# Expert choice of head pairs in tiles 1 and 2: other places in the order of the steps

## The diff under test

In `plan(t)`, for tiles 1 to 3, the last 17 hops of `choice(2)` go at one hop a third instead of one every two thirds. The first 11 hops of `choice(4)` stand at thirds 25 to 35 instead of 40 to 60, its last 10 at thirds 68 to 86 instead of 62 to 80, and `choice(6)` begins at third 92 instead of 86. Tile 0 keeps its places. What is computed stays as it is. The branch is on `t`, so tile 3, which has no next tile to prepare, is changed too.

```diff
     steps += spaced(0, 0, 1, first_hops) + placed(0, 5, (0, ("sub_save", 1)))
-    steps += spaced(0, 6, 2, choice(2)[4:])
-    steps += spaced(0, 40, 2, choice(4)) + spaced(0, 86, 2, choice(6))
+    if t:
+        steps += spaced(0, 6, 1, choice(2)[4:]) + spaced(0, 25, 1, choice(4)[:11])
+        steps += spaced(0, 68, 2, choice(4)[11:]) + spaced(0, 92, 2, choice(6))
+    else:
+        steps += spaced(0, 6, 2, choice(2)[4:]) + spaced(0, 40, 2, choice(4)) + spaced(0, 86, 2, choice(6))
```

## What the kernel has to compute

```python
q = (hn @ w_peer_query).reshape(B, S, PEER_HEADS, 2, PEER_HALF_DIM)
sub_scores = jnp.einsum('bshpd,hpnd->bshpn', q, peer_sub_keys)
top_s, top_i = lax.top_k(sub_scores, 16)
cand_s = top_s[..., 0, :, None] + top_s[..., 1, None, :]          # 16 x 16 candidates
best_s, best_pos = lax.top_k(cand_s.reshape(B, S, 8, 256), 16)
expert_idx = jnp.take_along_axis(cand_i, best_pos, axis=-1)
gates = jax.nn.softmax(best_s, axis=-1)
a = jax.nn.gelu(jnp.einsum('thkd,td->thk', peer_u[expert_idx], xb))
y = jnp.einsum('thk,thkd->td', a * gates, peer_v[expert_idx])
```

## The kernel as it stood

| | before |
|---|---|
| median of 3 runs | 1729.72 us |
| profiled execution, its time / its span | 1730.79 us / 1729.0 us |
| busy: TensorE, VectorE, ScalarE, GpSimd | 75%, 74%, 39%, 60% |
| mean DMA rate over the span | 384 GB/s |
| moved by DMA | 663.62 MB, of it 536.94 MB gathered rows |
| chain that ended last | DMA 39%, TensorE 21%, GpSimd 13%, VectorE 11% |

### Its profile

How to read it: one execution, slowest core, us unless ns; L and a number is a source line. 1 busy time by engine, 2 the same in 40 slices (tenths; PEclk the granted TensorE clock), 3 DMA queues, 4 the chain that set the end, 5 groups by cost and what they waited for, 6 DMA issues and landing times.

```text
span 1729.0 us, 14754 instructions
## 1 busy us (share of the span) xinstructions
PE 1289.3 (75%) x3852; PEld 639.0 (37%) x3852; DVE 1278.5 (74%) x2688; ACT 679.2 (39%) x1926; POOL 1043.9 (60%) x1031
## 2 busy tenths in 40 slices
PE   7999797867868678987777687988777755555555
PEld 3445445533423234643433233653433321111111
DVE  1912789796657779978756787979665998988776
ACT  2322348643322346853422244964323232122112
POOL 0000467776656666777665666777655677777773
PEclk9999999999988898989889788998899988888877
DMA  9376999999999999999999999999999999999996
GB/s 339 110 242 227 372 378 409 408 409 409 409 409 409 408 407 404 377 407 409 409 409 409 409 410 409 391 382 409 409 410 410 409 403 409 409 410 409 409 410 276
DMA packets 189652, 663.62 MB, mean 384 GB/s; under 512 B 22145, under 2 KB 29697, under 8 KB 189313
## 3 DMA queue, kind: packets, MB, share of 16 engines
q0 software_dynamic: 147456, 536.94, 78.3%
q1 hardware_dynamic: 41536, 123.91, 19.1%
q10 hardware_dynamic: 576, 1.84, 0.3%
HBM read 660.50 MB, written 2.10 MB: 383 GB/s over the span
## 4 chain that ended last, share of the span: by engine, by line
DMA 39%; PE 21%; POOL 13%; DVE 11%; issue 8%; ACT 8%; SPq 0%; DVEq 0%; ACTq 0%; POOLq 0%
DMA ring<-in_peer_v,idx 24%; DMA ring<-in_peer_u,idx 14%; POOL ring L709 13%; PE acc L1670 5%; DVE ring L1320 4%; PE g L1477 4%; ACT arena L845 2%; DVE y L1337 2%; PE g L1452 2%; PE g L1464 2%; PE acc L1464 1%; PE tp L1395 1%; ACT ta L803 1%; PE g L1457 1%; PE g L1635 1%
## 5 line engine op out<-in xcount | busy, mean ns | idle before, releaser
L1670 PE MATMUL acc<-ring,diag 128*128 128x512 f32 x1024 | 599.7, 716 | 349.3 <-DMA ring<-in_peer_v,idx 320.7
L709 POOL DMA_INDIRECT ring<-in_peer_u,idx x512 | 511.8, 1000 | 372.6 <-DVE idx L1286 188.7
L709 POOL DMA_INDIRECT ring<-in_peer_v,idx x512 | 531.6, 1038 | 291.3 <-PE acc L1670 127.9
L1320 DVE CUSTOM_DVE_ANT_0 ring<-ring,g 128x1024 f32<-128x1024 f32 x500 | 603.7, 1215 | 67.0 <-DMA ring<-in_peer_u,idx 63.6
L1670 PEld LDWEIGHTS acc<-ring,diag 128*128 128x128 f32 x1024 | 202.8, 216 | 657.0 <-issue 601.2
L1337 DVE SCALAR_TENSOR_TENSOR y<-ring,weight,y 128x1024 f32<-128x1024 f32 x196 | 251.5, 1283 | 177.7 <-DMA ring<-in_peer_v,idx 160.4
L949 ACT ACTIVATE gelu_a<-a_all 128x2 f32<-128x2 f32 x256 | 51.6, 201 | 640.6 <-DVE a_all L1320 639.7
L1477 PE MATMUL g<-wring,ta 128*128 128x512 f32 x608 | 287.1, 615 | 8.7 <-ACT ta L860 5.9
L1477 PEld LDWEIGHTS g<-wring,ta 128*128 128x128 f32 x608 | 120.4, 200 | 163.7 <-issue 148.5
L845 ACT ACTIVATE arena<-ident,conv_wT 128x128 f32<-128x128 f32 x372 | 116.7, 388 | 41.3 <-PE tp L1602 40.9
L952 ACT ACTIVATE weight<-gate,gelu_a 128x1 f32<-128x1 f32 x512 | 123.0, 287 | 8.4
(11 more groups left out here) (230 smaller groups left out, 1143.1 us busy)
## 6 DMA issues: line engine op xcount, KB each, us to landing
wring<-in_w_peer_query SPq DMA_DIRECT2D x56, 512.0 KB, 6.9
wring<-in_w_mix_out SPq DMA_DIRECT2D x32, 512.0 KB, 7.3
wring<-in_w_mem_q SPq DMA_DIRECT2D x32, 512.0 KB, 7.1
wring<-in_w_mem_out SPq DMA_DIRECT2D x32, 512.0 KB, 7.2
wring<-in_w_in SPq DMA_DIRECT2D x26, 512.0 KB, 7.9
wring<-in_w_mem_kv SPq DMA_DIRECT2D x16, 512.0 KB, 5.1
ring<-in_peer_u,idx POOLq DMA_INDIRECT x512, 12.7
ring<-in_peer_v,idx POOLq DMA_INDIRECT x512, 12.7
```

The lines of the kernel that those rows point to most:

```text
L709: pool.indirect_dma_start(ring[:, number % RING, :], None, dram[table], bass.IndirectOffsetOnAxis(ap=idx[:, t % 2, s:s + 1], axis=0)) \
L1320: dve.tensor_tensor_reduce(out=ring[:, number % RING, :], in0=ring[:, number % RING, :], in1=row_of(t) if in_sbuf else g23, scale=1.0, sca ...
L1670: ins = pe.matmul(acc[:, b * 512:(b + 1) * 512], diag[:, n % DIAGS, :], ring[:, number % RING, b * 512:(b + 1) * 512], start=beat == 0, st ...
```

## Timing with the edit

New time over old: 1.0043, so close to no change.

The changed kernel takes 1735.38 us (median of 6 runs, 1732.53 to 1740.61), beside 1729.79 us for the kernel before (6 runs, 1725.66 to 1731.13). The ratio is 1.0043, with a 95% interval of 1.0031 to 1.0055: slower by 0.43%, about 7 us, and above the forecast range. (The means of the two sets lie 7.3 us apart, the medians 5.6 us.) The profiled execution took 1737.2 us, with a span of 1735.4 us against 1729.0 us.

The account below looks back on a forecast made before the run. DMA was taken to bound nearly the whole run; 3 us won back in the heads, less 1 us for the front, is 2 us, giving 1728 us, between 1719 and 1735 us.

Parts of the forecast that it names:

- the dips of its rate at the attention heads: Heads of tiles 1 and 2: DMA below 410 GB/s; all that can come back is 8.9 us, 0.5%.
- The front has 16 us idle on VectorE in 80: Thirteen more hops, estimated at 9 to 10 us, fit ahead of the heads; DMA may be pinched by about a microsecond.
- ScalarE limits the heads by freeing the ring's places late: In the heads, ScalarE makes the weights and diagonals that free the ring's places; most of the DMA loss stays.
- a third of the dip, 3 us: Heads of tiles 1 and 2: the part of the lost DMA time expected to come back, 3 us.
- The indices still come in time: Indices come before GpSimd wants them: the third choice is published near third 78 for a need near 87.
- The strongest way to the other side: Packed front starves DMA in both tiles: 4 us lost in each, nothing won, 1737 us; no chance of its own.
- "Slower": Whole kernel: the outcome of being slower by over 0.3%, chance 0.13.

Follow-up runs that it names:

- the late part alone: Kernel before with only the last ten hops of the third choice at thirds 68 to 86 and the fourth choice from third 92; 1728.47 us, ratio 0.9996.

## Looking back

### Why the prediction was wrong

Forecast was 1728 us, within 0.3% of before, for a change that moves VectorE's choice of experts away from the next tile's attention heads. Measured was 1735.4 us, 0.43% slower. The main cause is the eleven hops of the third choice (single steps of the choice of experts for one pair of heads) packed at one a third, thirds 25 to 35, just ahead of the attention heads. With the third choice so split but the second at its old pace the kernel took 1738.0 us, ratio 1.0044; with the quicker second choice alone 1728.2 us, ratio 0.9998; with the late part alone 1728.5 us, ratio 0.9996. The last of these differs from the first only in where the eleven hops stand. That their place costs the time is shown; the way from there to the lost DMA time is shown only in part.

- **DMA bounds the run, and at most 8.9 us can be won in the dips of its rate at the attention heads.** Right as a reading: in these two profiles the time is told by what DMA loses against 410 GB/s. Between 660 and 760 us and between 1060 and 1160 us this loss grew from 9.5 to 15.8 us, as much as the span grew. Nothing was won.
- **The front has 16 us idle on VectorE in 80, so about 10 us of hops fit, at about 1 us.** This is the step that failed. The front is the next tile's preparation, ahead of its attention heads. The idle time was summed over the whole of it, but eleven of the hops land on its last part. There, from 650 to 677 us, VectorE had only 3.4 us idle for hops that took about 10 us (0.9 us each, where 0.7 was reckoned), and afterwards it was busy 26.8 of 27 us. The front's own steps wait in the same order: the heads' first row maximum on VectorE came 5.7 us later in tile 1 and 8.0 us later in tile 2, some 2.6 of them carried over. ScalarE waited 8.6 us for dot products where it had waited 0.9, and DMA ran at 386 instead of 402 GB/s. The price was the whole loss, not 1 us: with the third choice split and the second at its old pace the ratio was 1.0044.
- **ScalarE limits the heads by freeing the ring's places late, so only a third of the dip, 3 us, comes back.** The 3 us did not come, and the reason was wrong in tile 1. From 680 to 740 us of the kernel before GpSimd hardly ever waited for a place (0.3 us in all): it issued gathers one after the other, 1.38 us apart, an estimate of 379 GB/s at 0.524 MB a gather, and the dip stood at 375 to 388 GB/s. That ScalarE is full in the heads was right, but so is VectorE. With VectorE relieved of all hops of the third choice in the heads (29.7 of 40 us busy) the eight row maxima took 38.6 us as before, with ScalarE at 38.7 of 40, and the time was 1728.2 us, ratio 0.9999. With three quarters of the diagonal matrices left out that ScalarE writes for the convolution (30.8 of 40 us busy) they took 38.7 us too, with VectorE at 39.8, ratio 1.0004. With both relieved they took 32.7 us in tile 1 and 36.1 us in tile 2, in a kernel that also had the eleven hops ahead of the heads. In the changed kernel itself the heads ran 1.8 and 1.2 us quicker, against starts that were later by more.
- **The indices still come in time.** Right: GpSimd's four waits for indices stand at the first choice of each tile in both kernels, and none at the third; they came to 188.4 us against 188.7 us.
- **The strongest way to the other side, the packed front starving DMA in both tiles, 1737 us.** This comes nearest to what happened, and nearly at that price, but its path is only partly borne out. In tile 1 the lag of 2.4 us that gathers had at 685 us was made up by 705 us, and the lasting 2.8 us were lost from there to 750 us. "Slower" was given a chance of 0.13.

The Trainium skill, page "Perfetto Trace Analysis", section "Optimization Strategy", says that the most-contended engine can change over a kernel's regimes (its stretches with different limits), and to look for gaps within the regime of interest. The trace agrees that they change: in the kernel before DMA stood at 405 GB/s from 592 to 672 us, with VectorE busy 64 of 80 us, and at 392 GB/s in the 48 us behind, with VectorE at 45.0 and ScalarE at 44.1 us. The last 27 us ahead of the heads, with 3.4 us idle, were already unlike the 80 us they were counted in.

The table loads between `exp` and `gelu` on ScalarE took 1283 ns each in this trace. The Trainium skill, page "ScalarE: Activation LUTs", section "What ACT_TABLE_LOAD costs", gives the same figure for the load, about 1283 ns, and the trace agrees. The section adds a drain and so comes to about 2.66 us a switch. Here the next instruction began 1.3 us after the load did, and the load at most 0.03 us after the end of the one before it (from 660 to 720 us), so a switch cost 1.3 us.

Left open: the same eleven hops placed earlier in the front, or spread out in the same place, weren't tried, so the runs don't part where they stand from how densely. No run lightened GpSimd's issuing of gathers, which may be what bounds the heads' dips. Nor was the change held to tiles 1 and 2 alone, but tile 3 shows no loss in the traces: from 1370 to 1700 us DMA ran at 409 GB/s after and 408 before.

### What to carry to other kernels

Before work is moved into an engine's idle time, sum the idle time over just the stretch where the moved work will run; here 80 us looked 16 us roomy and the 27 us that counted had 3.4 us, for about 10 us of work. When two engines are both full in a stage, taking work from one alone may win nothing: here the stage took 38.6 and 38.7 us with one of them relieved, and 38.6 us before. And before a dip is put down to engines that free buffers late, look whether the engine that issues the transfers waited for a buffer at all.

### What the runs showed of the hardware that was not expected

A gather took longer to issue beside a TENSOR_TENSOR or SCALAR_TENSOR_TENSOR of VectorE, whose two inputs are tensors: 1.14 us in the mean for the 257 gathers that overlapped one, against 0.94 us for the 261 that did not (kernel before, 570 to 1380 us). From 680 to 740 us, with gathers back to back, 1.38 us apart, DMA stood at 388 and then 375 GB/s. No run took the two apart on purpose.

A third engine stood close behind the two full ones. With VectorE and ScalarE both relieved in the heads, TensorE showed 40.0 of 40 us busy, and VectorE waited for it 4.0 us in all before five of the eight row maxima. The ends of TensorE's instructions are modelled in the profile, so this is a sign and no proof.

And a profile with a smaller dip did not mean a faster kernel. With the third choice wholly behind the heads DMA ran at 407 GB/s from 680 to 720 us in the profiled execution, which at 1724.2 us was the fastest of eleven; their median was 1728.2 us, beside 1728.5 us for the kernel before.
